# Second block's mixers and attention written per token tile, tile 0's placed among the last two gather passes

**Profiler page.** One profiled execution on the slowest core, in us unless ns is written; L12 is line 12 of the kernel. 1 busy time (PEld: TensorE's weight loads), 2 busy tenths in 40 slices (PEclk: granted clock), 3 DMA queues, 4 the chain that ended last, 5 costly groups with the idle time before them and its releaser, 6 DMA issues. The chain is left out here.

```text
span 2368.7 us, 16839 instructions
## 1 busy us (share of the span) xinstructions
PE 1609.6 (68%) x5324; PEld 988.5 (42%) x5324; DVE 1369.9 (58%) x2980; ACT 316.6 (13%) x756; POOL 991.4 (42%) x1049
## 2 busy tenths in 40 slices
PE   8989600077656549775746977004778998999997
PEld 7556500033224236322524523001333877588743
DVE  1032599978697865888885688897453154210002
ACT  1121000011112111111211111001112123100002
POOL 0000067767765555775556577676770000000000
PEclk9859855589976679977668998556998965799998
DMA  7303289999999999999999999999994840123521
GB/s 248 124 1 142 89 332 410 410 406 409 409 379 400 403 405 391 407 400 400 397 405 405 381 409 398 405 410 409 409 409 167 226 145 1 43 100 125 186 80 53
DMA packets 229369, 694.37 MB, mean 293 GB/s; under 512 B 21102, under 2 KB 35133, under 8 KB 228642
## 3 DMA queue, kind: packets, MB, share of 16 engines
q0 software_dynamic: 148576, 540.09, 58.2%
q1 hardware_dynamic: 80706, 153.22, 17.9%
HBM read 690.61 MB, written 2.62 MB: 293 GB/s over the span
## 5 line engine op out<-in xcount | busy, mean ns | idle before, releaser
L271 PE MATMUL bank<-ROWS,DG 128*128 128x512 f32 (+1 forms) x1032 | 494.5, 637 | 269.2 <-ACT DG L954 150.4
L869 POOL DMA_INDIRECT ROWS<-in_peer_u,IDX x512 | 484.3, 946 | 410.9 <-DVE ROWS L914 195.6
L914 DVE SCALAR_TENSOR_TENSOR ROWS<-ROWS,XP 128x1024 f32<-128x1024 f32 x512 | 607.7, 1216 | 48.2 <-DMA ROWS<-in_peer_u,IDX 37.9
L869 POOL DMA_INDIRECT ROWS<-in_peer_v,IDX x512 | 490.4, 958 | 233.6 <-issue 117.2
L918 DVE SCALAR_TENSOR_TENSOR XP<-ROWS,GATE,XP 128x1024 f32<-128x1024 f32 x252 | 323.6, 1284 | 195.7 <-DMA ROWS<-in_peer_v,IDX 192.1
L271 PEld LDWEIGHTS bank<-ROWS,DG 128*128 128x128 f32 x1032 | 205.8, 204 | 551.2 <-issue 384.9
L271 PE MATMUL bank<-XT,ring 128*128 128x256 f32 (+2 forms) x1488 | 278.2, 349 | 3.3 <-ACT XT L301 1.2
L271 PEld LDWEIGHTS bank<-XT,ring 128*128 128x128 f32 (+1 forms) x1488 | 246.5, 193 | 36.0 <-issue 8.7
L271 PE MATMUL bank<-ring,XT 128*128 128x512 f32 (+6 forms) x608 | 234.0, 546 | 8.4 <-ACT XT L301 3.4
L354 POOL TENSOR_TENSOR stat<-stat,CN 128x2 f32<-128x2 f32 x5 | 3.5, 704 | 503.4 <-DVE stat L443 454.0
L271 PEld LDWEIGHTS bank<-ring,XT 128*128 128x128 f32 x608 | 116.6, 207 | 121.3 <-issue 106.6
(11 more groups left out here) (354 smaller groups left out, 1530.6 us busy)
## 6 DMA issues: line engine op xcount, KB each, us to landing
ring<-in_peer_w_q SPq DMA_DIRECT2D x12, 2048.0 KB, 18.9
ring<-in_ple_w_gate SPq DMA_DIRECT2D x9, 2048.0 KB, 8.9
ring<-in_a_w_in SPq DMA_DIRECT2D x6, 2048.0 KB, 10.2
ROWS<-in_peer_u,IDX POOLq DMA_INDIRECT x512, 12.3
ROWS<-in_peer_v,IDX POOLq DMA_INDIRECT x512, 10.2
ring<-in_b_w_out SPq DMA_DIRECT2D x4, 2048.0 KB, 25.1
ring<-in_ffn_w_gate SPq DMA_DIRECT2D x3, 2048.0 KB, 7.9
ring<-in_ffn_w_up SPq DMA_DIRECT2D x3, 2048.0 KB, 7.6
```

Of the source, the lines that this page charges most:

```text
L271: return mm(out_, lhsT, rhs, start=start, stop=stop, skip_group_check=True)
L869: G.indirect_dma_start(ROWBUF[slot(n, c)][:, :], None, tables[table], bass.IndirectOffsetOnAxis(IDX[:, tt, c:c + 1], axis=0)).then_inc(row ...
L914: V.scalar_tensor_tensor(row, row, 1.0, XP[:, :], ALU.mult, ALU.mult, accum_out=ACTV[:, tt, c:c + 1]).then_inc(row_used, 1)
```

**Starting point.**

- median of 3 runs: 2365.89 us (2363.3 to 2370.29)
- profiled execution, its own time: 2370.49 us
- its span in the profile: 2368.7 us
- mean granted TensorE clock: 0.789
- busy: PE, VectorE, ScalarE, GpSimd: 1609.6, 1369.9, 316.6, 991.4 us
- HBM read: 690.61 MB, 293 GB/s over the span

**Reference program.**

```python
# first block, each of two peer layers (8 heads x 16 picks = 128 picks a token)
act  = gelu(sum_d x[t, d] * peer_u[idx[t, c], d])          # table u
x    = norm(ALPHA * x + sum_c gate[t, c] * act[t, c] * peer_v[idx[t, c]])  # table v
x    = x + (p @ ple_w_proj) * sigmoid(x @ ple_w_gate)      # "embed"
# second block
h = rms_norm_2(x, mix_norm_g[i])
z = h @ w_in[i]                                            # 1024 -> 2600
(nq, kc, vc, ks_, vs_, kw, vw, ng, cu, gq, gk, gv, ga, gr) = jnp.split(z, split_at, axis=-1)
kc, vc = compress_kv(kc, ...), compress_kv(vc, ...)        # blocks of 32 tokens, stride 16
y_nsa  = nsa_attention(...)                                # 8 heads, causal, three branches
y_conv = conformer_conv(...)                               # causal, 31 taps
y_gla  = gla_chunked(...)                                  # chunks of 64 tokens, a running state
x = x + jnp.concatenate([y_nsa, y_conv, y_gla], axis=-1) @ w_out[i]
h = rms_norm_2(x, ffn_norm_g[i])
x = x + (jax.nn.silu(h @ ffn_w_gate[i]) * (h @ ffn_w_up[i])) @ ffn_w_down[i]
gate = jax.nn.sigmoid(rms_norm_2(x, ple_norm_g[i]) @ ple_w_gate[i])
x = x + (p[i] @ ple_w_proj[i]) * gate
return rms_norm_2(x, final_norm_g)
```

**Patch.**

1. `mixers_in`, `nsa_attention` and `mixers_out` take a tile. What tile 1 needs of tile 0 (keys, values, the last 30 columns of the convolution's input, the state, the bias) stays in buffers of its own.
2. Tile 0's three phases stand behind tile 0's last embed phase, inside pass 6, with calls of `gather_some`; tile 1's stand after pass 7. Their weights (`w_in_2`, the compression's `w1`, `w_out_2`) are read twice.
3. Pass 7 is no longer shared with TensorE.
4. The feed forward holds the activations as the stationary operand, 512 columns of weights moving, and transposes the gated product (22 blocks for each tile).
5. The bias strips are prepared at the start of the program and loaded by the SP queue; the ring grows by three buffers, not two. Tile 0's norms take their inverse root from ScalarE and VectorE.

```diff
-MORE = (SLOTS - 4) * D // SLOT
+MORE = SLOTS * D // SLOT
...
+        enter_ple(1, "10")
+        enter_tail(0)
+        enter_ple(1, "11")
         last_gather.append(len(stream))
...
+        enter_tail(1)
...
+        SHARED = (1, 3, 5)
...
-            return passes[n][2] == "v" and c % (2 * RUN) >= RUN
+            return n in SHARED and c % (2 * RUN) >= RUN
...
+                phase(embed, X, "ple_gate10_", "ple_proj10", 1, tiles=(0,))
+                for tt in range(TT):
+                    if tt == 1:
+                        phase(peer_done, 7)
+                        phase(embed, X, "ple_gate11_", "ple_proj11", 1, tiles=(1,), with_pool=True)
+                    with ExitStack() as own:
+                        QT = sb("QT2", [P, NH // 2, P], F32, own)
+                        NG = sb("NG", [P, NH, 3], F32, own)
+                        phase(mixers_in, tt, QT, NG, kept, with_pool=by_pool(tt))
+                        phase(nsa_attention, tt, QT, NG, kept)
+                    phase(mixers_out, tt)
+                    if tt == 0:
+                        phase(weigh, 6)
+            phase(ffn, BOTH, with_pool=True)
+            phase(last, BOTH, with_pool=True)
+            phase(final_norm, BOTH, with_pool=True)
...
-                for i in range(2):
-                    pe_colpair(PE, w, f"nq{i}", XT, [256 * i, 256 * i + 128])
-                weight_read("n_in0", "nq1")
+                pe_colpair(PE, w, "nq", XT, [0, 128, 256, 384], t=t)
+                weight_read(f"n_in{tt}0", "nq")
...
+                def conv_steps(j_from, j_to):
+
+                    for j in range(j_from, j_to):
+                        for c in range(2):
+                            x = CH[:, c, tt * P + j:tt * P + j + P]
...
+                        if j % 3 == 2:
+                            gather_some(1)
+
+                conv_steps(0, 16)
+                gather_some(3)
...
             @block.vector
             def _(dve):
-                for n in range(6):
-                    V.tensor_copy(G6[:, :, n], NG[:, 1 - n % 2, :, branch[n]]).then_inc(*tick("dve_step"))
                 for i in range(NH + 2):
+                    gather_some(2)
                     if i < NH:
...
+        def add_to_x(names, tt, rows):
+
+            for cb, name in enumerate(names):
+                s = slice(cb * 512, cb * 512 + 512)
+                gather_some(rows)
+                V.wait_ge(bank_ready(name), turn(name))
+                V.tensor_tensor(X[:, tt, s], X[:, tt, s], result(name)[:, :], ALU.add).then_inc(bank_free(name), 1)
...
+                for e in range(steps):
+                    for s in "gu":
+                        pe.wait_ge(*landed(f"ff{s}{tiles[-1]}{e}"))
+                        for tt in tiles:
+                            pe_rows(PE, slot_of(f"ff{s}{tiles[-1]}{e}"), f"{s}{e}{tt}", XT, tt, 0, wide[e])
+                        weight_read(f"ff{s}{tiles[-1]}{e}", f"{s}{e}{tiles[-1]}")
+                    if e > 0:
+                        turn_step(e - 1)
```

More of the change, by code:

```diff
@@ L1601, in _, with pe_turn_halves @@
                 dve_token_norm(tt, "b_ln", beside=1)
-        def dve_rms(key, done="h_ready"):
-            dve_mean_square(key, D, EPS2)
-            for tt in range(TT):
+        def pe_turn_halves(tt, tag, src, wait_name, k=0):
+            for g in range(2):
+                PE.wait_ge(*nth(wait_name, 2 * k + g + 1))
+                name = f"{tag}{tt}{g}"
+                b = job(name)
+                if turn(name) > 1:
+                    PE.wait_ge(bank_free(name), turn(name) - 1)
+                for j in range(4):
+                    last = tr(b[:, j * P:(j + 1) * P], src[:, tt, (4 * g + j) * P:(4 * g + j + 1) * P], ident)
+                last.then_inc(bank_ready(name), 1)
@@ new lines, in pe_turned, with by_pool, rms_cells, act_rms @@
+        def pe_turned(tiles, tag):
+            for tt in tiles:
+                for g in range(2):
+                    PE.wait_ge(bank_free(f"{tag}{tt}{g}"), turn(f"{tag}{tt}{g}"))
+        def by_pool(tt):
+            return tt == TT - 1
+        def rms_cells(tt):
+            return stat[:, 12 + tt:13 + tt], stat[:, 52 + tt:53 + tt]
+        def act_rms(key, tiles):
+            for k, tt in enumerate(tiles):
+                A.activation(Y[:, tt, :], X[:, tt, :], ACT.Square, accum_out=rms_cells(tt)[0]).then_inc(*tick(key + "_sq"))
+            if not by_pool(tiles[-1]):
+                act_root(key + "_var", 1, key + "_root", *rms_cells(tiles[0]))
@@ new lines, in pool_rms, with _, dve_rsqrt @@
+        def pool_rms(block, key, tiles):
+            if by_pool(tiles[-1]):
+                @block.gpsimd
+                def _(pool):
+                    for k, tt in enumerate(tiles):
+                        pool_power(key + "_var", k + 1, key + "_rstd", rms_cells(tt)[0])
+        def dve_rsqrt(key, tt, cells, root, n=1):
+            if by_pool(tt):
+                V.wait_ge(*nth(key + "_rstd", n))
+            else:
+                V.wait_ge(*nth(key + "_root", n))
+                dve_rstd(cells, root)
@@ new lines, in dve_rms @@
+        def dve_rms(key, tiles, done="h_ready"):
+            for k, tt in enumerate(tiles):
+                cells, root = rms_cells(tt)
+                V.wait_ge(*nth(key + "_sq", k + 1))
+                V.tensor_scalar(cells, cells, 1.0 / D, EPS2, ALU.mult, ALU.add).then_inc(*tick(key + "_var"))
+                gather_some(1)
+                V.wait_ge(*now(key + "_var"))
+            for k, tt in enumerate(tiles):
+                cells, root = rms_cells(tt)
+                dve_rsqrt(key, tiles[-1], cells, root, k + 1)
@@ new lines, in mixers_in @@
+        def mixers_in(block, st, tt, QT, NG, kept):
+            KS, VS, CT, CH, STB, QBD, AM, HID, KCMP, VCMP, CWT, POST, BIAS = (kept[k] for k in (
+                "KS", "VS", "CT", "CH", "STB", "QBD", "AM", "HID", "KCMP", "VCMP", "CWT", "POST", "BIAS"))
+            t = slice(tt * P, (tt + 1) * P)
+            j0, j1 = ((0, N0), (N0, NCMP))[tt]
+            nb = j1 - j0
+            chunks = (2 * tt, 2 * tt + 1)
+            states = [c for c in chunks if c < NCH - 1]
+            FLT = sb("FLT", [P, 2, CB // 2, NKV * nb], F32, st)
+            SGC = sb("SGC", [P, 2, P], F32, st)
+            CACC = sb("CACC", [P, 2, P], F32, st)
+            CV = sb("CV", [P, CC], F32, st)
+            CV2 = sb("CV2", [P, CC], F32, st)
+            GAT = sb("GAT", [GR, P], F32, st)
+            LX = sb("LX", [P, GK], F32, st)
+            LA = sb("LA", [P, GK], F32, st)
+            E1 = sb("E1", [P, P], F32, st)
+            E2 = sb("E2", [P, P], F32, st)
+            E3 = sb("E3", [P, P], F32, st)
+            BS = sb("BS", [P, P], F32, st)
+            QG = sb("QG", [P, P], F32, st)
+            KG = sb("KG", [P, P], F32, st)
+            KDC = sb("KDC", [P, P], F32, st)
+            KDT = sb("KDT", [P, GK], F32, st)
+            GVS = sb("GVS", [P, GV], F32, st)
+            GRS = sb("GRS", [P, GV], F32, st)
+            GO = sb("GO", [P, GV], F32, st)
+            GSQ = sb("GSQ", [P, GV], F32, st)
+            GST = sb("GST", [P, 2, GH], F32, st)
+            conv_cells, conv_root = stat[:, 8 + tt:9 + tt], stat[:, 54 + tt:55 + tt]
@@ new lines, in _ @@
+                pe_vector("mix", "mix")
+                if tt == 0:
+                    b = ready("post")
+                    for k in range(2):
+                        last = tr(b[:, k * 16:(k + 1) * 16], CPOS[:, k, :], ident[0:CB // 2, 0:CB // 2])
+                    last.then_inc(bank_ready("post"), 1)
+                    b = ready("cwt")
+                    for k in range(2):
+                        last = tr(b[:, k * 32:k * 32 + CW], CONVW[:, k * P:(k + 1) * P], ident[0:CW, 0:CW])
+                    last.then_inc(bank_ready("cwt"), 1)
@@ L1771, in _ @@
[L1771 to L1777 removed]
+                b = ready("kdt")
+                tr(b[:, 0:P], KDC[:, :], ident).then_inc(bank_ready("kdt"), 1)
@@ new lines, in _ @@
+                for c in states:
+                    pe.wait_ge(bank_free(f"sd{c}"), turn(f"sd{c}"))
+                b = ready("go")
+                for h in range(GH):
+                    mul(b[:, h * DV:(h + 1) * DV], AM[:, h, :], GVS[:, h * DV:(h + 1) * DV], h == 0, False)
+                for c in chunks:
+                    if c:
+                        r = GCH * (c % 2)
+                        last = mul(b[r:r + GCH, 0:GV], QG[:, r:r + GCH], STB[:, c - 1, :], False, True)
+                last.then_inc(bank_ready("go"), 1)
@@ L1957, in _ @@
-                for tt in range(TT):
-                    V.wait_ge(bank_ready(f"la{tt}"), turn(f"la{tt}"))
-                    b = result(f"la{tt}")
-                    V.tensor_tensor(LX[:, tt, :], b[:, 0:GK], small("gla_b_alpha_2"), ALU.add).then_inc(bank_free(f"la{tt}"), 1)
-                V.wait_ge(bank_free("la0"), turn("la0"))
-                V.wait_ge(bank_free("la1"), turn("la1"))
```

(162 more changed lines are left out.)

792 lines of the change are left out of this document (294 added, 498 removed).

**Effect.** Slower: a run takes 0.52% more time than it did.

The changed kernel took 2380.30 us (median of 8 runs, 2377.77 to 2382.64) against 2368.45 us for the kernel before in the same sessions (8 runs): a ratio of 1.0052, 95% interval 1.0041 to 1.0063. It is slower by 12 us; the two profiled spans, 2379.2 and 2368.7 us, differ by 10.5. The forecast was 2380 us.

A forecast was written before the change was run, and what follows sets the result against it. Passes 6 and 7 were taken to run at the gathers' pace, 410 GB/s, with TensorE setting the end behind pass 7. Pass 6 gains 90 us, 76 are saved: about 14 slower, 2380 us, between 2340 and 2415.

The forecast's parts named there:

- What leaves the tail: Phases behind pass 7: `mixers_in` saves 44 us, attention about 24, `mixers_out` 15, the feed forward loses 10; sum 73 saved.
- The feed forward: In the tail: it keeps its columns, 230 us, and adds 44 transposes; 10 us lost.
- The growth of pass 6: Tile 0's phases in pass 6: VectorE work about 60 us less 5 hidden, waits 30, second weight reading 5; 90 longer.
- The fixed places of the rows: In pass 6: VectorE waits 30 us or so for TensorE and ScalarE, because `gather_some` calls stand at fixed places.
- Time lost in pass 6 is not regained: Passes 6 and 7: supply and consumption are nearly equally fast, so the 90 us lost in pass 6 stay lost.
- Pass 7 without TensorE's share: Pass 7: 128 rows at about 1.32 us against 1.28, no 7 us of products behind; 3 us saved with colder TensorE.
- The way to the other side: Pass 6: rows cover the waits after all, it grows by 55 us alone, time 2345 us; faster given 0.31.

**Why the prediction was right.**

The time was forecast at 2380 us, slower by 14, and came out 2380.3, slower by 12. That it came out so close is luck in good part. The forecast had 76 us leave (73 from the phases behind the gathers, 3 from pass 7) and 90 enter pass 6, the gather pass that tile 0's phases were placed beside. Measured, 88 us left the phases behind the gathers and 89 entered pass 6 (182.9 us became 272.3), so these two are level. The main cause of the lost gain is this growth of pass 6. What makes the kernel slower than before on top of it are 6.0 us at the program's end, which the forecast did not have, and 3.2 in pass 7 with the embed phase behind it, which it had with the other sign.

**What leaves the tail.** Forecast 44 for the mixers' input phase, 24 for attention, 15 for the output product; measured 45.4, 27.1 and 15.8. Right, and for the reasons given: TensorE ends these phases, the projections' narrow products gain less than half (89 us became 54), and attention's products shrink to two thirds (7.20 us to 4.64 for a head).

**The feed forward.** Forecast 10 us lost by 44 transposes; measured nothing. A transpose took 0.11 us at a granted clock of 1.00 (8 in 0.88 us), under 5 us in all, so the term was oversized by a factor of two. The products with 512 moving columns took 227 us where the products before took 230, and the start of the phase was 2 us shorter, which together gave as much back.

**The growth of pass 6.** Forecast 90, measured 89.4, but for other reasons than given; this is the step that failed inside a right sum. It was put as 55 us of VectorE's own work paid one to one, 30 of waits, and 5 for reading 19 MB of weights again. The trace has 46 us more busy time of VectorE and 44 more idle time. With tile 0's weights cut to an eighth of their bytes and every instruction kept, the kernel took 2346.6 us and pass 6 grew by 58 us, not 89: the weights cost 31 us, six times their term, and work and waits together 58 where 85 were forecast. The two errors, 26 too little and 27 too much, cancelled; that is luck. The traces show how the weights cost it: a 2 MB block took 22 to 40 us to land, TensorE waited 33 us for them, VectorE waited 19 behind TensorE at two places, and its waits for rows were 15.4 us against 1.8 with the lighter weights. With 16 us of VectorE's convolution left out, the kernel took 2378.8 us, and pass 6 was no shorter: that work hid in the same waits, so work and waits may not be added up as they were.

**The fixed places of the rows.** The forecast gave them as the reason that waits stay uncovered; right. Twelve of the rows, moved within one phase to where VectorE stood still, shortened pass 6 by 9 us and brought the kernel to 2367.4 us; the other 4 us lie in stretches that the edit did not touch.

**Time lost in pass 6 is not regained.** Right: in the two slices with the waits (a slice is a fortieth of the span) the DMA rate fell from 409 GB/s to 280 and 321, and pass 7 behind them went at VectorE's 1.32 us a row from its first row to its last.

**Pass 7 without TensorE's share.** Forecast 3 us saved; its own rates give 2 (7 us of products behind the last row, less 128 rows at 0.04 us more), and less with the colder TensorE that it names. Measured, 3.2 us were lost with the embed phase, and with the share put back alone the kernel took 2373.7 us, 6.6 less, of which 4 to 5 stand in this stretch. The rates make 171 us shared and 169 unshared, up to the sums behind the rows; the traces have 168.0 and 170.8. The 7 us of products did go away, and the embed phase cost nearly the same (32.5 us against 32.1). The step that failed is the length of the rows themselves, 3 us too long for the shared pass and 2 too short for the other. With the share put back the stretch took 197.9 us, less than the 200.1 of the kernel before; that the buffers stood full at its start, which only a consumer faster than the supply can use, would explain it and was not tested.

**What was not forecast.** 6.0 us between the last VectorE operation and the end of the program, without which the loss would have been about 5 us. They come from GpSimd's closing DRAIN instruction, which took 8.72 us instead of 1.21 and ended last; why it takes longer is open.

**The way to the other side.** It was put as waits covered by rows, pass 6 growing by 55, 2345 us. The run with the lighter weights came to 58 us of growth and 2346.6 us, but by fewer bytes; rows moved into the waits gave 9 us.

**What to carry to other kernels.**

Before work is moved beside a stream that the DMA queues bound, count its weights: here the 19 MB that were read twice cost 31 us, where 5 had been put down. An estimate from the kernel before, whose pass moved 404 GB/s: these bytes alone are 47 us of transfers. VectorE's 46 us of added work could have run in the same time, and yet the pass grew by 89, with engines waiting in turn for late blocks and for each other. Ask which engine works in order behind a late block, and who waits for that engine. Idle time of an engine helps only where the stream beside it has room as well: VectorE was 92% busy in pass 6, and half idle in pass 7, which it shared with TensorE (busy 83 of 160 us), but there the transfers had no room either, at 408 GB/s; no run put tile 0's phases there. Work split in two halves does not cost two halves (143 us for one tile where both had taken 246), and calls that interleave at fixed places should be placed by the waits of the trace. When a wait is put down to an engine that had long been done, look at every engine's last instruction before a run is built on it.

**What the runs showed of the hardware that was not expected.**

Weight blocks of 2 MB on SP's queue took 22 to 40 us to land beside indirect gathers, at 386 GB/s in all; cut to 256 KB they took 5 to 10 us. GpSimd's closing DRAIN took 8.72 us in all eight builds of the rewritten kernel and 1.21 in both of the kernel before, though it began 3 us after GpSimd's last operation had ended. In the changed kernel the last of the other engines was done 6.3 us before it; why it differs is open. TensorE's granted clock was 0.50 throughout the unshared pass 7 and 0.89 in the shared pass 7 of the kernel before, and still the norm and the embed phase behind it took 32.5 us against 32.1.
